# A routed expert layer: from pairs of experts with 64 slots to quads with 32 slots and a ring of weight buffers

**Profiler page.** One profiled execution on the slowest core, in us unless ns is written; L12 is line 12 of the kernel. 1 busy time (PEld: TensorE's weight loads), 2 busy tenths in 40 slices (PEclk: granted clock), 3 DMA queues, 4 the chain that ended last, 5 costly groups with the idle time before them and its releaser, 6 DMA issues.

```text
span 2084.1 us, 29978 instructions
## 1 busy us (share of the span) xinstructions
PE 2029.4 (97%) x12969; PEld 1501.9 (72%) x12969; DVE 676.2 (32%) x916; ACT 615.6 (30%) x725; POOL 9.4 (0%) x41
## 2 busy tenths in 40 slices
PE   7999999999999999999799999999999999999997
PEld 7999999999999999999745555355554455553552
DVE  4433566446555545544301011111011110111112
ACT  5333543345564333434311111111111111111112
POOL 1000000000000000000000000000000000000000
PEclk9999999999999999999899999999999999999999
DMA  7556555454445666568779999999999999999973
GB/s 235 182 182 192 171 162 162 143 182 122 122 139 175 191 188 194 183 206 283 282 299 383 387 385 429 385 387 386 387 418 395 382 392 386 386 426 386 390 305 156
DMA packets 202618, 580.79 MB, mean 279 GB/s; under 512 B 14420, under 2 KB 174632, under 8 KB 177208
## 3 DMA queue, kind: packets, MB, share of 16 engines
q1 hardware_dynamic: 202552, 579.82, 73.6%
HBM read 577.70 MB, written 2.10 MB: 278 GB/s over the span
## 4 chain that ended last, share of the span: by engine, by line
PE 94%; DVE 2%; DMA 1%; ACT 1%; SPq 1%; issue 0%; DVEq 0%; ACTq 0%
PE ps L986 21%; PE ps L635 13%; PE ps L636 13%; PE ps L637 13%; PE ps L959 11%; PE ps L1004 11%; PE ps L970 5%; PE ps L994 1%; PE ps L769 1%; DMA at<-in_w_in_dram 1%; PE ps L745 1%; PE ps L701 0%; DVE wlo L1368 0%; PE ps L715 0%; PE ps L987 0%
## 5 line engine op out<-in xcount | busy, mean ns | idle before, releaser
L1368 DVE TENSOR_TENSOR wlo<-at,whi 128x2048 fp32r<-128x2048 f32 x156 | 357.0, 2291 | 313.4 <-ACT whi L1090 313.3
L986 PE MATMUL ps<-at,at 128*64 128x512 f32 x1024 | 445.1, 592 | 2.6 <-DVE at L1667 1.4
L987 PE MATMUL ps<-at,at 128*64 128x512 f32 x1024 | 445.2, 592 | 0.0
L635 PE MATMUL ps<-hThi,whi 128*128 128x256 f32 x1408 | 394.2, 280 | 1.1 <-DVE wlo L1368 1.1
L636 PE MATMUL ps<-hTlo,whi 128*128 128x256 f32 x1408 | 392.4, 279 | 0.0
L637 PE MATMUL ps<-hThi,wlo 128*128 128x256 f32 x1408 | 392.4, 279 | 0.0
L1090 ACT ACTIVATE whi<-at 128x2048 fp32r<-128x2048 f32 x156 | 298.0, 1914 | 257.6 <-PE ps L637 211.0
L986 PEld LDWEIGHTS ps<-at,at 128*64 128x64 f32 x1024 | 140.0, 137 | 293.5 <-issue 293.5
L637 PEld LDWEIGHTS ps<-hThi,wlo 128*128 128x128 f32 x1408 | 267.0, 190 | 0.0
L635 PEld LDWEIGHTS ps<-hThi,whi 128*128 128x128 f32 x1408 | 264.6, 188 | 1.7 <-DVE wlo L1368 1.3
L636 PEld LDWEIGHTS ps<-hTlo,whi 128*128 128x128 f32 x1408 | 264.6, 188 | 0.0
(11 more groups left out here) (277 smaller groups left out, 2340.4 us busy)
## 6 DMA issues: line engine op xcount, KB each, us to landing
at<-in_expert_w_down_dram SPq DMA_DIRECT2D x64, 2048.0 KB, 11.1
at<-in_expert_w_up_dram SPq DMA_DIRECT2D x64, 2048.0 KB, 17.1
at<-in_expert_w_gate_dram SPq DMA_DIRECT2D x64, 2048.0 KB, 12.6
at<-in_w_in_dram SPq DMA_DIRECT2D x116, 1024.0 KB, 5.3
at<-in_w_out_dram SPq DMA_DIRECT2D x16, 1024.0 KB, 7.4
at<-in_w_br_moba_dram SPq DMA_DIRECT2D x8, 1024.0 KB, 5.8
at<-in_w_br_gla_dram SPq DMA_DIRECT2D x8, 1024.0 KB, 5.8
at<-in_w_br_nsa_dram SPq DMA_DIRECT2D x8, 1024.0 KB, 5.8
```

The costliest lines, as they stand in the source:

```text
L635: mm(o, ah, bh, start=start, stop=False)
L986: mm(ps[0:SLOTS, 0, :], xk, unit_g[u][:, j], start=k == 0, stop=k == KT - 1)
L987: a = mm(ps[SLOTS:P, 0, :], xk, unit_u[u][:, j], start=k == 0, stop=k == KT - 1)
L1368: v.tensor_tensor(wlo[:, slot], raw[:, rslot], whi[:, slot].bitcast(F32), ALU.subtract).then_inc(s_lo, 1)
```

**Starting point.**

- median of 3 runs: 2080.24 us (2079.39 to 2083.51)
- span of the profiled execution: 2084.1 us
- PE, DVE, ACT busy: 97%, 32%, 30% of the span
- DMA: 580.79 MB in 202618 packets, mean 279 GB/s

**Task.**

```python
grp = argmax(ht @ rg_w + rg_b)                 # 4 groups
e_in = the 8 expert logits of that group
top_v, top_i = top_k(e_in, 2)                  # 2 of 32 experts for each token
w = softmax(top_v) * p_grp
y[tok] += w * ((silu(x @ w_gate[e]) * (x @ w_up[e])) @ w_down[e])
```

**Patch.** An expert has 32 slots, and four experts (a quad) are worked on together: expert e of the quad has the column tile 32e to 32e+31 of the PE array, for gate, up and down. The weights go through a ring of five buffers (bays) of 4 MB. A quad takes 12 bays: 8 that hold alternately a quarter of the gate rows and of the up rows of four experts, and 4 that each hold 512 of the 2048 output columns of down. A bay is loaded by four transfers of 1 MB, one for each expert; SP loads bay b as soon as PE has used bay b-5. In a gate or up transfer a partition reads 8 KB that lie together, in a down transfer four pieces of 2 KB at a distance of 8 KB. The silu and the product stand ahead of the transpose. A chunk of 512 output columns is scattered one chunk behind `down`, through two PSUM banks. `npass` is 1 for up to 32 rows, and its count takes fewer DVE instructions. All loops over quads are unrolled.

```diff
-SLOTS = 64
+SLOTS = 32
+QUAD = 4
+GU_BAYS, DN_BAYS = 8, FT
+NSLOT = 5
...
+            def load_bay_part(b, e):
+                n, i = divmod(b, BAYS)
+                slot = b % NSLOT
+                ex = QUAD * n + e
+                if i < GU_BAYS:
+                    src = (gate_v, up_v)[i % 2][ex, :, 4 * (i // 2):4 * (i // 2) + 4].rearrange("p j f -> p (j f)")
+                else:
+                    c = i - GU_BAYS
+                    src = down_v[ex, :, :, c * W:c * W + W]
...
+                if i == 13:
+                    load_bay_part(1, 2)
+                    load_bay_part(1, 3)
...
+            for b in range(NSLOT, NBAY):
+                sp.wait_ge(s_bay, b - NSLOT + 1)
+                for e in range(QUAD):
+                    load_bay_part(b, e)
...
+            def gather(q, n):
+
+                pe.wait_ge(s_G, q * NQ + (n + 1))
+                if n >= 2:
+                    pe.wait_ge(s_add, q * (8 * NQ) + 8 * n)
+                for rd in range(4):
+                    if rd == 2:
+                        pe.wait_ge(s_xgA, q * (2 * NQ) + (2 * n + 1))
+                    if rd == 3:
+                        pe.wait_ge(s_xgD, q * (2 * NQ) + (2 * n + 1))
+                    for i in range(4):
+                        k = 4 * rd + i
+                        o = ps[:, 6 + rd % 2, i * P:i * P + P]
+                        for t in range(TT):
+                            last = mm(o, h2[:, t, :].rearrange("p (c k) -> p k c", k=KT)[:, k], Gb[:, t],
+                                      start=t == 0, stop=t == TT - 1)
+                    last.then_inc(s_xg, 1)
...
+            def gate_up(q, n):
+                pe.wait_ge(s_xgA, q * (2 * NQ) + (2 * n + 2))
+                pe.wait_ge(s_xgD, q * (2 * NQ) + (2 * n + 2))
+                for i in range(GU_BAYS):
+                    w = landed(q, BAYS * n + i)
+                    for j in range(4):
+                        k = 4 * (i // 2) + j
+                        for e in range(QUAD):
+                            last = mm(ps[SLOTS * e:SLOTS * e + SLOTS, i % 2, :], xgT[:, k, SLOTS * e:SLOTS * e + SLOTS],
+                                      w[:, e, j * FF:j * FF + FF], start=k == 0, stop=k == KT - 1)
+                    last.then_inc(s_bay, 1)
...
+            def turn_mid(q, n):
+                pe.wait_ge(s_mid, q * NQ + (n + 1))
                 for j in range(FT):
...
+                    last = nc.tensor.transpose(ps[:, 0, j * P:j * P + P],
+                                               hs.rearrange("p (c j) -> p j c", j=FT)[:, j], ident)
+                last.then_inc(s_tr, 1)
...
+            def down(q, n, c):
+                if c == 0:
+                    pe.wait_ge(s_hm, q * NQ + (n + 1))
+                w = landed(q, BAYS * n + GU_BAYS + c)
+                for j in range(FT):
+                    for e in range(QUAD):
+                        last = mm(ps[SLOTS * e:SLOTS * e + SLOTS, 2 + c, :], hmid[:, j, SLOTS * e:SLOTS * e + SLOTS],
+                                  w[:, e, j * W:j * W + W], start=j == 0, stop=j == FT - 1)
+                last.then_inc(s_bay, 1)
...
+            def scatter(q, n, c):
+                if c == 0:
+                    pe.wait_ge(s_STc, q * NQ + (n + 1))
+                pe.wait_ge(s_osb, q * (4 * NQ) + (4 * n + c + 1))
+                for t in range(TT):
+                    i = 2 * c + t
+                    if i < 2 and n < NQ - 1:
+                        if t == 0:
+                            pe.wait_ge(s_xgA, q * (2 * NQ) + (2 * n + 4))
+                        else:
+                            pe.wait_ge(s_xgD, q * (2 * NQ) + (2 * n + 4))
+                    else:
+                        pe.wait_ge(s_add, q * (8 * NQ) + (8 * n + i + 7))
+                    mm(ps[:, 6 + t, :], STb[:, t * P:t * P + P], osb[c % 2], start=True, stop=True).then_inc(s_sc, 1)
...
+                gather(q, 0)
+                for n in range(NQ):
+                    gate_up(q, n)
+                    if n < NQ - 1:
+                        gather(q, n + 1)
+                    turn_mid(q, n)
+                    down(q, n, 0)
+                    for c in range(1, 4):
+                        down(q, n, c)
+                        scatter(q, n, c - 1)
+                    scatter(q, n, 3)
...
+            def quad(q, n):
+
+                act.wait_ge(s_bay, q * NBAY + (BAYS * n + GU_BAYS - 1))
+                A(hs, ps[:, 0, :], ACT.Silu).then_inc(s_silu, 1)
+                if n < NQ - 1:
+                    copy_xg(q, n + 1, 0)
+                    copy_xg(q, n + 1, 2)
+                act.wait_ge(s_tr, q * NQ + (n + 1))
+                A(hmid.rearrange("p j s -> p (j s)"), ps[:, 0, :], ACT.Copy).then_inc(s_hm, 1)
...
+                for c in range(4):
+                    act.wait_ge(s_bay, q * NBAY + (BAYS * n + GU_BAYS + c + 1))
+                    if c >= 2:
+                        act.wait_ge(s_sc, q * (8 * NQ) + (8 * n + 2 * c - 2))
+                    A(osb[c % 2], ps[:, 2 + c, :], ACT.Copy).then_inc(s_osb, 1)
...
-            for t in range(TT):
-                for c in range(4):
-
-                    act.wait_ge(s_add, npass * (8 * NPAIR) + (4 * t + c + 1))
+            for c in range(4):
+                for t in range(TT):
+
+                    act.wait_ge(s_add, npass * (8 * NQ) + (2 * c + t + 1))
...
+            link(v.tensor_tensor(over, rs[:, 10, 0:1].to_broadcast([P, T // SLOTS]), thr, ALU.is_gt))
+            link(v.tensor_reduce(rs[:, 11, 0:1], over, AX_X, ALU.add))
```

More of the change, by code:

```diff
@@ L53 @@
 FT = FF // P
-SLOTS = 64
-NPAIR = NE // 2
+SLOTS = 32
+QUAD = 4
+NQ = NE // QUAD
+GU_BAYS, DN_BAYS = 8, FT
+BAYS = GU_BAYS + DN_BAYS
+NBAY = NQ * BAYS
+NSLOT = 5
+SLOT_USES = [(NBAY - i + NSLOT - 1) // NSLOT for i in range(NSLOT)]
 W = 512
@@ L295, in build @@
         xgT = sm(0, 2048).rearrange("p (k s) -> p k s", k=KT)
-        osb = sm(2048, 2048)
-        gusb = sm(4096, 512)
-        hmid = sm(4608, 256).rearrange("p (j s) -> p j s", j=FT)
+        osb = [sm(2048 + W * i, W) for i in range(2)]
+        hs = sm(3072, W)
+        hmid = sm(3584, W).rearrange("p (j s) -> p j s", j=FT)
         Sb = sm(4864, 256).rearrange("p (a s) -> p a s", a=TT)
@@ L302, in build @@
         iota = sm(5632, SLOTS)
+        thr, over = sm(5664, 8), sm(5672, 8)
         posm = sm(5696, 64).rearrange("p (a e) -> p a e", a=TT)
@@ L322, in build @@
         M = sm(5380, 64).rearrange("p (a n) -> p a n", a=TT)
[L324 to L330, removed]
+        UN = QUAD * USIZE
+        REGION = (4, 2, 1, 0, 3)
+        bay = [ar(r * UN, UN).rearrange("p (e n) -> p e n", e=QUAD) for r in REGION]
+        gfb = sm(0, D)
+        ssfp = sm(3072, TT * 4).rearrange("p (a c) -> p a c", a=TT)
         s_x = [sem(f"s_x{t}") for t in range(TT)]
@@ L505, in _ @@
-            load_gate(1, 1, 1)
+            load_bay_part(1, 1)
+            for b in (3, 4):
+                for e in range(QUAD):
[3 more added lines that the diff above has]
+                for e in range(QUAD):
+                    load_bay_part(b, e)
             sp.wait_ge(s_route, 1)
             npass = sp.value_load(npass_i[0:1, 0:1], min_val=1, max_val=T // SLOTS)
[L510 to L523, removed]
@@ L973, in gate_up @@
[L973 to L988, removed]
@@ new lines, in landed @@
+            def landed(q, b):
+                slot = b % NSLOT
+                pe.wait_ge(s_land[slot], q * (64 * SLOT_USES[slot]) + 64 * (b // NSLOT + 1))
+                return bay[slot]
+            def gate_up(q, n):
[5 more added lines that the diff above has]
+                        k = 4 * (i // 2) + j
+                        for e in range(QUAD):
+                            last = mm(ps[SLOTS * e:SLOTS * e + SLOTS, i % 2, :], xgT[:, k, SLOTS * e:SLOTS * e + SLOTS],
+                                      w[:, e, j * FF:j * FF + FF], start=k == 0, stop=k == KT - 1)
+                    last.then_inc(s_bay, 1)
@@ L1681, in pair, with make_s @@
-            def pair(m, e, first, last_of_pass):
-                n = m * 2
-                if not last_of_pass:
-                    make_g(e + 2)
-                if not first:
-                    adds(m - 1, 0)
-                middle(n)
-                if not first:
-                    adds(m - 1, 1)
-                middle(n + 1)
-                if not last_of_pass:
-                    copy_xg(m + 1)
-                    dve.wait_ge(s_ST, m + 1)
-                    make_s(e + 2)
+            def make_s(n):
+                for t in range(TT):
+                    for e in range(QUAD):
+                        x = QUAD * n + e
+                        ins = v.tensor_scalar(Sb[:, t, e * SLOTS:e * SLOTS + SLOTS], iota, posm[:, t, x:x + 1],
+                                              wgt[:, t, x:x + 1], ALU.is_equal, ALU.mult)
+                ins.then_inc(s_Sm, 1)
@@ L1696, in _ @@
             with dve.Fori(0, npass) as q:
-                base = q * NPAIR
                 make_s(0)
```

(11 more changed lines are left out.)

246 lines of the change are left out of this document (65 added, 181 removed).

**Effect.** Run time went down by 2.9%.

The changed kernel takes 2020.16 us (median of 4 runs, 2012.95 to 2027.58); the kernel before took 2080.89 us in the same runs. The ratio is 0.9705, with a 95% interval from 0.968 to 0.973. The profiled execution took 2020.9 us, its span is 2019.2. The forecast was 2016 us, the predicted span 2019.7.

What follows compares the result with a forecast made beforehand. PE bounded the kernel before, the weight transfers after: bay 5's bytes from 1061.2, 935.5 us of stream and a 23 us end give 2019.7, 64.4 us less; 2080.24 - 64.4 = 2016 us, range 1978 to 2056.

Steps and rivals of the forecast that it cites:

- predicted span: Whole profiled execution: 2019.7 us against 2084.1 before, 64.4 us less.
- a line: Weight transfers: 7.7 ns per piece plus 37.3 ns per KB, giving 419 GB/s at 8 KB and 390 at 2 KB.
- a seam: Gather to first down bay: 21 to 25 us without a freed bay, covered; rival, dry 8 us at seven, chance 0.04.
- an empty queue at the start: Ahead of bay 5: first bay done at 1059.8 us, bay 5's bytes flowing from 1061.2.
- a sum: Whole kernel: bay 5's bytes from 1061.2, 91 bays in 935.5 us, then an end of 23 us, to 2019.7.
- the granted clock would be below 1.00 in places: Expert stage: a sign that PE waits for weights; no size given for the stage.
- the steps: Gate, up and down: one matmul for each of four experts, 0.87 us a step, 48 steps a quad.
- the last bay: End of the kernel: PE's work on the final down bay, 3.5 us of the 23 us end.

**What to carry to other kernels.**

When a change hands the bound from one engine to the transfers, price the transfers anew by piece size, from stretches of the trace that already have a full queue: two sizes give a line, and here pieces of 8 KB for 2 KB made the stream 28 us shorter. A ring need only be as deep as the longest stretch in which the consumer frees nothing (here three bays, some 30 us of transfers, covered a seam of 19 us, and two did not); beyond that, what counts is how early the first buffer comes free, as each us of an empty queue at the start came back at the end. Where misses of several us cancel in a sum, compare its terms with the trace one by one, and count from an event at the start of the changed stage.

**What was not expected of the hardware.**

That the granted clock would be below 1.00 in places was expected; how far was not. In a stage in which PE waits 4.2 us on average ahead of 73 of the 96 bays, it was 0.83 as a mean, with stretches at 0.50 (1.2 GHz), where the earlier trace rows have 1.00. With the steps doubled it was 0.97, at the same rate of the transfers (408 GB/s against 409), so the lower clock cost nothing while the transfers set the pace. It shows in the last bay: 5.93 us, not 3.5.

The part ahead of the gather, with the same code, ended up to 11 us apart between the ten profiled executions. Most of the difference is there by the last `w_out` unit, which SP issued between 977.5 and 987.7 us. What makes it stays open.
